# A decoder-layer kernel on one core: tiles 1 to 3 of the expert layer computed densely over all 16,384 experts, tiles 0 and 4 still by gathered rows

## The chip, the cores and the metric

The kernel runs on one core of a Trainium2 chip. The metric is the device time of one execution in microseconds. TensorE (PE), VectorE (DVE), ScalarE (ACT), GpSimd (POOL) and the DMA queues issued by SyncE (SP) and GpSimd run side by side and are ordered by semaphores. Everything is float32.

## The reference, cut to what matters

One inference step of one layer, for 512 prompt tokens and 64 sample tokens, with 2048 columns. After the mixer (latent attention beside gated linear attention) comes an expert layer in which each expert is one neuron, and then an embedding stage gated by a sigmoid.

```
q = (xb @ w["peer_w_q"]).reshape(PEER_BLOCK, PEER_HEADS, 2, PEER_DKEY // 2)
s1, s2 = ...                                # scores against two tables of 128 keys
...                                         # top 16 of each, top 16 of the 256 sums, expert e = i1 * 128 + i2
gate = jax.nn.softmax(top_s.astype(F32), -1)
act = jax.nn.gelu(jnp.einsum("td,thkd->thk", xb, w["peer_u"][e]).astype(F32), approximate=False)
coef = (gate * act).astype(xb.dtype)
return jnp.einsum("thk,thkd->td", coef, w["peer_v"][e])
```

Each token takes 8 heads x 16 = 128 experts; `peer_u` and `peer_v` have 16384 rows of 2048 floats each (134 MB each).

## The kernel before, in words

Tokens are tiled by 128: tiles 0 to 3 are the prompt, tile 4 (`PT`) the 64 sample tokens. `GROUPS = [[0], [1, 2], [3, 4]]` go through the mixer one after the other.

TensorE's program is one fixed order. For group 0 it is the norm transposes, the input projections `in0_0` and `in1_0` (`project`, L826), then `mixing(0)` interleaved with the input projection of group 1 (`ahead`, L1288). For the other groups it is `mixing(g)`: latent attention (and the sample's attention for tile 4), linear attention, `out{g}` (L826), the ffn norm's transposes (L798), `queries` (L1251) and the key scores (L1261). `in0_2` and `in1_2` stand between the scores of group 1 and `mixing(2)`. Then come the embedding passes `gate0`, `gate1` (`project`, L826, and `embed`, L848) and a sample embedding. `slabs` streams the weights as pieces of 1 MB into four slots of `W`.

VectorE's program has two parts. One is the chain: the steps of the mixer, `best_keys` (the top 16 keys) and `route` (the top 16 sums, expert numbers, gates), and the embedding, written as a generator `woven()`. The other is the gathered rows. For unit u (one head of one prompt tile; there are 36) each of its 16 experts costs two rows of 128 x 2048: `dot_products` (L1968) takes a row of `peer_u` for each token, and `weighted_sum` (L1993) a row of `peer_v`. That makes 576 + 576 rows. The list `ROWS_BEFORE` says how many rows have to be done before each step of the chain. `STEPS_BEFORE` does the same for the GELUs (L2485) of ScalarE, whose program is in order too.

```
            def row_taken():

                rows_taken[0] += 1
                while steps_taken[0] < len(ROWS_BEFORE) and ROWS_BEFORE[steps_taken[0]] <= rows_taken[0]:
                    step()
```

GpSimd issues an indirect DMA for each row (`gathers`, L2549, 1 MB each) into a ring of 8 slots, each as soon as its slot is free. It also issues the gathers of the cached pages, at the rows that `PAGES_BEFORE` names. `z_rows` (ScalarE) empties the banks of `in0_g` and `in1_g`; its first half for group 2 waits until `best_keys` of tiles 1 and 2 is done.

Of the kernel before, what the change touches and what calls it, by code (L numbers as in the profile page):

```python
# [20 lines left out]
ALU = mybir.AluOpType  # L21
# [6 lines left out]
P = 128  # L28
# [53 lines left out]
ROUTES = [r for g in GROUPS for t in g for r in ([(t, 0, 2), (t, 2, PH)] if t == g[0] else [(t, 0, PH)])]  # L82
# [48 lines left out]
RING = 8  # L131
TILE_OF = [t for t in range(T) for _ in range(FIRST_UNITS[t], FIRST_UNITS[t + 1])]
# [3 lines left out]
for _u in range(UNITS):  # L136
    GATHERS.append((_u, 0))
    if _u:
        GATHERS.append((_u - 1, 1))
GATHERS.append((UNITS - 1, 1))  # L140

PAGES_BEFORE = [395, 395, 395, 402, 404, 414, 414, 426, 428, 440, 440, 451, 452, 462, 467, 476]

ROWS_BEFORE = [
# [2480 lines left out]
```

## Time and profile before

| | |
|---|---|
| median of 3 runs | 4337.53 us (4334.4 to 4338.32) |
| profiled execution, span | 4331.6 us |
| VectorE busy | 3288.1 us (76%) |
| TensorE busy | 2254.9 us (52%) |
| GpSimd busy | 2201.2 us (51%) |
| DMA | 1599.51 MB, mean 369 GB/s |
| mean granted TensorE clock | 0.730 |

The profiled execution's span lies 5.9 us under the median of the runs. Every float32 matmul of the source shows as two TensorE records in the trace (1920 records of L826 for 960 matmuls), and every `dot_products` row as two VectorE records (the product with its sum, and the reading of the accumulator).

### The profile page before, as it was taken

To read this page: it belongs to the slowest core of one execution; us is meant where nothing else is said; L and a number is where in the kernel's file an instruction comes from. 1 tells how busy PE (TensorE), PEld (TensorE's weight loads), DVE (VectorE), ACT (ScalarE), POOL (GpSimd) and SP (SyncE) were. 2 spreads that over 40 slices of the span, in tenths; PEclk is the share of its full clock that TensorE was granted. 3 is DMA by queue.
4 is the path that set the end of the run, shared out by engine and by line. 5 is a ranking of instruction groups with operands and counts; after the bars stand their busy time and mean duration, and the time that the engine had idled before them with its cause. 6 is when DMAs were issued, how large, how long until landed. Compare 5 with 4: busy or idle time off the path is not lost.

```text
span 4331.6 us, 24058 instructions
## 1 busy us (share of the span) xinstructions
PE 2254.9 (52%) x8238; PEld 1342.1 (31%) x8238; DVE 3288.1 (76%) x3700; ACT 522.0 (12%) x1098; POOL 2201.2 (51%) x1216
## 2 busy tenths in 40 slices
PE   8999815425899492779942457710000920000755
PEld 4456403213475131367731222710000410000322
DVE  0130699997667998868889856699999699988673
ACT  2220112122002001212212010000001000001001
POOL 0000365744332556468775653345667368877441
PEclk9999956657999796767865678955555965555877
DMA  8658789988997999989999899988989999999996
GB/s 294 250 223 287 303 357 364 422 323 335 424 423 299 422 424 414 353 356 365 406 374 360 347 400 413 405 345 339 399 365 405 424 415 422 422 407 422 424 408 234
DMA packets 261153, 1599.51 MB, mean 369 GB/s; under 512 B 27763, under 2 KB 49459, under 8 KB 91750
## 3 DMA queue, kind: packets, MB, share of 16 engines
q0 software_dynamic: 176064, 1268.30, 72.0%
q1 hardware_dynamic: 83078, 320.64, 19.5%
q10 hardware_dynamic: 1888, 9.03, 0.5%
q8 instruction: 65, 1.06, 0.1%
q14 instruction: 58, 0.48, 0.0%
HBM read 1554.75 MB, written 42.56 MB: 369 GB/s over the span
## 4 chain that ended last, share of the span: by engine, by line
PE 31%; DVE 30%; POOL 16%; DMA 13%; issue 7%; ACT 2%; SPq 0%; DVEq 0%; ACTq 0%; POOLq 0%
POOL ring L2549 16%; PE bank L826 14%; DVE ring L1968 11%; DVE total L1993 9%; DMA ring<-in_peer_v,idx_all 5%; DMA ring<-in_peer_u,idx_all 5%; PE bank L1251 4%; PE bank L1288 3%; PE bank L929 1%; PE bank L891 1%; PE bank L800 1%; PE bank L1079 1%; DMA front<-in_cache_kv_latent,page_rows 1%; DVE front L1744 1%; PE bank L1093 1%
## 5 line engine op out<-in xcount | busy, mean ns | idle before, releaser
L1993 DVE SCALAR_TENSOR_TENSOR total<-ring,gate_all,total 128x2048 f32<-128x2048 f32 x571 | 1341.8, 2350 | 188.0 <-DMA ring<-in_peer_v,idx_all 164.5
L2549 POOL DMA_INDIRECT ring<-in_peer_u,idx_all x576 | 1062.2, 1844 | 795.7 <-DVE total L1993 359.1
L2549 POOL DMA_INDIRECT ring<-in_peer_v,idx_all x576 | 1072.2, 1861 | 711.9 <-DVE total L1993 376.3
L1968 DVE CUSTOM_DVE_ANT_0 ring<-ring,xrow 128x2048 f32<-128x2048 f32 x576 | 1297.5, 2287 | 169.4 <-DMA ring<-in_peer_u,idx_all 167.5
L826 PE MATMUL bank<-front 128*128 128x512 f32 (+3 forms) x1920 | 838.3, 594 | 68.9 <-ACT front L2115 64.6
L800 PE MATMUL bank<-inv_diag,front 128*128 128x128 f32 (+1 forms) x304 | 61.9, 391 | 1159.3 <-DVE inv_diag L1378 1102.2
L826 PEld LDWEIGHTS bank<-front 128*128 128x128 f32 (+1 forms) x1920 | 338.4, 181 | 558.5 <-issue 554.5
L800 PEld LDWEIGHTS bank<-inv_diag,front 128*128 128x128 f32 (+1 forms) x304 | 58.9, 299 | 1164.2 <-DVE inv_diag L1378 1098.2
L1251 PE MATMUL bank<-front 128*128 128x128 f32 (+2 forms) x1536 | 257.0, 329 | 20.5 <-DMA front<-in_peer_w_q 17.4
L1251 PEld LDWEIGHTS bank<-front 128*128 128x128 f32 x1536 | 239.8, 192 | 39.3 <-DMA front<-in_peer_w_q 20.3
L2574 POOL DMA_DIRECT2D ring<-in_w_in x12 | 10.7, 894 | 342.8 <-PE bank L1288 239.6
L1373 DVE RECIPROCAL st<-st 128x1 f32<-128x1 f32 (+1 forms) x20 | 3.2, 161 | 225.8 <-ACT st L2049 225.8
L1288 PE MATMUL bank<-ring 128*128 128x490 f32 x384 | 163.8, 574 | 2.1 <-ACT front L2115 2.1
L2485 ACT ACTIVATE dots<-dots 128x16 f32<-128x16 f32 x36 | 7.7, 215 | 804.2 <-DVE dots L1968 759.3
L913 PE MATMUL bank<-ident,front 128*128 128x128 f32 (+1 forms) x20 | 4.6, 380 | 170.9 <-DVE front L1426 99.4
L1288 PEld LDWEIGHTS bank<-ring 128*128 128x128 f32 x384 | 70.4, 190 | 74.7 <-issue 71.6
L1196 PE MATMUL bank<-front 128*128 128x128 f32 (+1 forms) x288 | 41.7, 314 | 93.0 <-DVE front L1695 81.9
L2501 POOL DMA_DIRECT2D xrow<-xn_dram x6 | 3.4, 573 | 163.1 <-DMA z_dram<-total 102.7
L1079 PE MATMUL bank<-ident,front 128*128 128x128 f32 x256 | 74.8, 395 | 7.4 <-DMA front<-in_cache_kv_latent,page_rows 5.8
L1575 DVE MAX8 front<-front 128x8 f32<-128x128 f32 (+1 forms) x80 | 19.2, 281 | 76.4 <-ACT front L2325 75.5
L1415 DVE TENSOR_TENSOR g_mla<-g_mla 128x128 f32<-128x128 f32 x1 | 0.3, 291 | 100.3 <-DMA g_mla<-in_qk_gain_q 100.3
L1119 PE MATMUL bank<-front 128*64 128x256 f32 x256 | 70.5, 444 | 6.9 <-ACT front L2357 6.9
(323 smaller groups left out, 2894.0 us busy)
## 6 DMA issues: line engine op xcount, KB each, us to landing
front<-in_w_in SPq DMA_DIRECT2D x64, 980.0 KB, 8.4
front<-in_w_out SPq DMA_DIRECT2D x48, 1024.0 KB, 9.1
front<-in_peer_w_q SPq DMA_DIRECT2D x48, 1024.0 KB, 13.3
front<-in_w_ple_gate SPq DMA_DIRECT2D x48, 1024.0 KB, 9.1
ring<-in_w_in POOLq DMA_DIRECT2D x12, 1960.0 KB, 10.5
front<-in_w_uq SPq DMA_DIRECT2D x6, 1536.0 KB, 10.7
ring<-in_peer_u,idx_all POOLq DMA_INDIRECT x576, 14.3
ring<-in_peer_v,idx_all POOLq DMA_INDIRECT x576, 16.0
```

The costliest lines, as they stand in the source:

```text
L800: mm = e.matmul(out, row, inv_diag[:R, :R], start=True, stop=True)
L826: mm = e.matmul(bank[4 * sl + c][:R, 0:ncol], XT[:, k, sl * P:sl * P + R], W[:, n % SLABS, c * ncol:(c + 1) * ncol], start=(k == 0), stop= ...
L891: mm = e.matmul(bank[c][:R, :], XT[:, k, 0:R], W[:, n % SLABS, c * BANK:(c + 1) * BANK], start=(k == 0), stop=False)
L929: mm = e.matmul(bank[j][:R, 0:2 * QK], cqT[:, slot(t), k, 0:R], wq[:, k, j * 2 * QK:(j + 1) * 2 * QK], start=(k == 0), stop=(k == 3))
L1079: e.transpose(bank[k][:, j * P:(j + 1) * P], latb[:, i, k * P:(k + 1) * P], ident[:, :])
L1093: mm = e.matmul(S, lt[0:ROPE, 2, j * P:(j + 1) * P], qrT[0:ROPE, b, :], start=False, stop=True)
L1119: e.matmul(bank[7][0:NS, 0:KVR], pTs[:, pg, :], latb[:, pg % HALF, :], start=(pg == 0), stop=False)
L1251: mm = e.matmul(bank[j][:, 0:ntok], W[:, n % SLABS, at:at + P], XT[:, k, 0:ntok], start=(k == 0), stop=(k == KD - 1))
L1288: mm = e.matmul(bank[6 + sl][:, 0:IN_BANK], xt[:, k, sl * P:(sl + 1) * P], chunk(n)[:, k % 8, :], start=(k == 0), stop=(k == KD - 1))
L1968: e.tensor_tensor_reduce(out=ring[:, b, :], in0=ring[:, b, :], in1=xrow[:, t % 2, :], scale=1.0, scalar=0.0, op0=ALU.mult, op1=ALU.add, ac ...
L1993: e.scalar_tensor_tensor(out=total, in0=ring[:, b, :], scalar=c1, in1=total, op0=ALU.mult, op1=ALU.add).then_inc(s("summed"), 1)
L2549: e.indirect_dma_start(out=ring[:, k % RING, :], out_offset=None, in_=a[("peer_u", "peer_v")[side]][0], in_offset=bass.IndirectOffsetOnAxi ...
```

## The change

Tiles 1, 2 and 3 no longer gather rows. Their route writes three rows of 128 picks per token (first key, second key, gate). `spread(j)` turns them into a table of gates: for each token, two one-hot matrices of 128 x 128 made by VectorE and one 128 x 128 matmul give the gate of every one of the 16384 experts; ScalarE copies these to a stage, and they are stored in `g_dram`. After `mixing(2)` TensorE goes through all experts for the 384 tokens in 32 blocks of 4 x 128 experts: `expert_scores` (4 x 16 matmuls with 384 moving columns), GELU on ScalarE, `weigh` on VectorE (times the gates), and `expert_sums` (4 x 3 x 4 matmuls with 512 moving columns), whose results VectorE adds to `acc`. Tile 0 (8 units) and tile 4 (4 units, two heads side by side on the partitions) keep their gathered rows: 384 in all, through a ring of 5 slots. The embedding passes are now `[[0], [1, 2], [3, 4]]`, all of them behind the dense pass and of one form; each but the first begins after the outputs of the one before are stored.

```diff
-PLE_GROUPS = [[0, 1], [2, 3], [4]]
+PLE_GROUPS = [[0], [1, 2], [3, 4]]
-UNITS = PH * PT + PH // 2
+GATHERED, DENSE = [0, PT], [1, 2, 3]
+UNITS = PH + PH // 2
+ND = P * len(DENSE)
+EB = 4
+NBLOCKS = ETILES // EB
+UNITS_V = 4 * len(DENSE)
+D_BUFS = 5
+V_BANKS = [2, 3, 6, 7]
-ROUTES = [r for g in GROUPS for t in g for r in ([(t, 0, 2), (t, 2, PH)] if t == g[0] else [(t, 0, PH)])]
+ROUTES = [(0, 0, 2), (0, 2, PH)] + [(t, 0, PH) for t in range(1, T)]
-RING = 8
+RING_SLOTS, RING = 8, 5
...
 ROWS_BEFORE = [
...
+    0, 0, 0, 0, 0, 0, 0, 0, 0, 0, 0, 0, 0, 0, 0, 0, 0, 0, 0, 0, 0, 0, 0, 0, 0, 0, 13, 13, 13, 13, 13, 13, 13,
...
```

The new list has 1207 entries (705 before). Its values at some places (counted from 0): entry 26 is 13 (17 before), entry 213 is 76 (168 before), entry 230 is 132, entry 409 is 148, entries 503 to 747 are 200, entry 748 is 204, entry 1163 is 383. The part that VectorE goes through:

```diff
             def woven():
                 yield from other_routes(0)
-                for g in range(1, len(GROUPS)):
-                    yield from mixer(g)
-                    yield from first_route(g)
-                    yield from other_routes(g)
-                for pg in range(2):
+                yield from mixer(1)
+                yield from first_route(1)
+                yield from other_routes(1)
+                yield from spread(0)
+                yield from spread(1)
+                yield from mixer(2)
+                yield from best_keys(PT - 1, 0, PH)
+                yield from route(PT - 1, 0, PH)
+                yield from spread(2)
+                yield from best_keys(PT, 0, PH)
+                yield from route(PT, 0, PH)
+                yield from experts()
+                for pg in range(len(PLE_GROUPS)):
                     yield from embedding(pg)
```

TensorE:

```diff
+                if g == LAST:
+                    for j in range(len(DENSE) - 1):
+                        now(spread(j))
...
+            turn_rows()
+            expert_scores(0)
+            expert_scores(1)
+            now(spread(len(DENSE) - 1))
+            for b in range(NBLOCKS):
+                expert_sums(b)
+                if b + 2 < NBLOCKS:
+                    expert_scores(b + 2)
...
+            def spread(j):
+
+                e.wait_ge(s("picks_ready"), j + 1)
+                for w in range(3):
+                    mm = e.transpose(bank[7][:, w * P:(w + 1) * P], picks[:, w, :], ident[:, :])
+                mm.then_inc(s("picksT_psum"), 1)
+                for q in range(G_GROUPS):
+                    n = j * G_GROUPS + q
+                    e.wait_ge(s("onehot_ready"), n + 1)
+                    if n >= 2:
+                        e.wait_ge(s("g_staged"), n - 1)
+                    for i in range(GROUP):
+                        mm = e.matmul(bank[4 + n % 2][:, i * P:(i + 1) * P], onehot[:, n % 2, 1, i, :], onehot[:, n % 2, 0, i, :],
+                                      start=True, stop=True)
+                    mm.then_inc(s("g_psum"), 1)
+                    yield
+                e.wait_ge(s("g_staged"), (j + 1) * G_GROUPS)
...
+            def expert_scores(b):
+
+                for i in range(EB):
+                    n, m = load_of("u", b, i), TURNS + EB * b + i
+                    e.wait_ge(d_sem(n), d_landed(n))
+                    e.wait_ge(s("dense_sb"), max(m - 1, TURNS))
+                    for k in range(KD):
+                        mm = e.matmul(bank[m % 2][:, 0:ND], d_bufs[d_buf(n)][:, k * P:(k + 1) * P], XD[:, k, :],
+                                      start=(k == 0), stop=(k == KD - 1))
+                    mm.then_inc(s("dense_psum"), 1)
+
+            def expert_sums(b):
+
+                e.wait_ge(s("c_ready"), b + 1)
                 for c in range(4):
...
+                    n = load_of("v", b, c)
+                    e.wait_ge(d_sem(n), d_landed(n))
+                    for sl in range(len(DENSE)):
+                        u = UNITS_V * b + len(DENSE) * c + sl
+                        if u >= len(V_BANKS):
+                            e.wait_ge(s("v_added"), u - len(V_BANKS) + 1)
+                        for i in range(EB):
+                            mm = e.matmul(bank[V_BANKS[u % len(V_BANKS)]][:, :], CT[b % 2][:, i, sl * P:(sl + 1) * P],
+                                          d_bufs[d_buf(n)][:, i * BANK:(i + 1) * BANK], start=(i == 0), stop=(i == EB - 1))
+                        mm.then_inc(s("v_psum"), 1)
```

VectorE:

```diff
+            def spread(j):
...
+                    for i in range(GROUP):
+                        t = GROUP * q + i
+                        e.tensor_scalar(onehot[:, n % 2, 0, i, :], iota[:, :], picksT[:, 0, t:t + 1], picksT[:, 2, t:t + 1],
+                                        ALU.is_equal, ALU.mult)
+                        ins = e.tensor_scalar(onehot[:, n % 2, 1, i, :], iota[:, :], picksT[:, 1, t:t + 1], None, ALU.is_equal)
+                    ins.then_inc(s("onehot_ready"), 1)
...
+            def weigh(b):
+
+                yield
+                e.wait_ge(s("dense_sb"), TURNS + EB * (b + 1))
+                e.wait_ge(s(f"pair_landed{b % 2}"), 16 * (H_GLA // 2 + b // 2 + 1))
+                ct = CT[b % 2].rearrange("p i (c n) -> p i c n", n=CHUNK)
+                e.tensor_tensor(ct, ct, GB[b % 2].rearrange("p c (i n) -> p i c n", i=EB), ALU.mult).then_inc(s("c_ready"), 1)
+
+            def add_sums(b):
+
+                for u in range(UNITS_V):
...
+                    e.wait_ge(s("v_psum"), n + 1)
...
+                        e.tensor_tensor(to, to, turned, ALU.add).then_inc(s("v_added"), 1)
+
+            def experts():
+
+                yield from weigh(0)
+                for b in range(NBLOCKS):
+                    if b + 1 < NBLOCKS:
+                        yield from weigh(b + 1)
+                    yield from add_sums(b)
+                yield
```

SyncE (each load is 1 MB into one of 5 buffers, the first 15 of them into only 2; `gates(b)` reads 0.8 MB of gates for a block):

```diff
+            turned_rows()
+            expert_columns(0)
+            expert_columns(1)
             e.wait_ge(s("route_ready"), len(ROUTES))
...
             e.wait_ge(s("sample_spread"), 32)
+            for b in range(NBLOCKS):
+                gates(b)
+                if b >= 2:
+                    expert_columns(b)
+                if b >= 1:
+                    expert_rows(b - 1)
+            expert_rows(NBLOCKS - 1)
             for pg in range(len(PLE_GROUPS)):
                 embedding_loads(pg)
```

## Rows read from the trace of the kernel before

**Rows 1.** The stages: PE, PEld, DVE, ACT, POOL busy, clock, DMA share, GB/s.

```profile
0.00:541.00 541.00, 504.86 (x1839) 284.22 (x1839) 129.57 (x342) 99.58 (x226) 57.05 (x49) 0.99 0.75 271
541.00:1057.00 516.00, 174.82 (x642) 116.98 (x642) 482.13 (x546) 109.70 (x225) 304.46 (x155) 0.61 0.88 357
1057.00:1324.00 267.00, 242.91 (x880) 161.93 (x880) 170.81 (x139) 27.10 (x55) 79.68 (x63) 0.96 0.99 409
1324.00:1637.00 313.00, 238.85 (x576) 92.72 (x576) 291.49 (x553) 24.00 (x59) 156.50 (x90) 0.86 0.95 392
1637.00:1860.00 223.00, 92.61 (x284) 47.36 (x284) 192.86 (x209) 45.52 (x92) 129.02 (x67) 0.64 0.95 379
1860.00:2170.00 310.00, 294.30 (x1643) 242.60 (x1643) 245.54 (x206) 66.58 (x126) 225.18 (x113) 0.75 0.93 375
2170.00:2552.00 382.00, 125.91 (x574) 90.40 (x573) 319.17 (x343) 55.78 (x113) 242.76 (x115) 0.60 0.93 367
2552.00:2832.00 280.00, 226.81 (x880) 139.61 (x880) 188.87 (x137) 22.60 (x52) 118.19 (x80) 0.92 1.00 408
2832.00:3348.00 516.00, 0.00 (x0) 0.00 (x0) 509.44 (x717) 13.57 (x21) 305.07 (x178) 0.50 0.92 368
```

**Rows 2.** Groups by line: busy, mean ns, idle before and its releasers.

```profile
L1993 DVE SCALAR_TENSOR_TENSOR total<-ring,gate_all,total 128x2048 f32<-128x2048 f32 x571 | 1341.8, 2350 | 188.0 <-DMA ring<-in_peer_v,idx_all 164.5 <-DVE front L1744 1.1 <-DVE total L1993 0.4
L1968 DVE CUSTOM_DVE_ANT_0 ring<-ring,xrow 128x2048 f32<-128x2048 f32 x576 | 1297.5, 2287 | 169.4 <-DMA ring<-in_peer_u,idx_all 167.5 <-DVE gate_all L1869 0.2 <-DVE front L1744 0.2
...
L826 PEld LDWEIGHTS bank<-front 128*128 128x128 f32 (+1 forms) x1920 | 338.4, 181 | 558.5 <-issue 554.5 <-ACT front L2115 1.4 <-ACT front L2394 1.4
...
L1902 DVE TENSOR_TENSOR front<-front,bank 128x512 f32<-128x512 f32 (+1 forms) x20 | 13.6, 680 | 54.5 <-ACT front L2410 50.8 <-PE bank L848 3.7
...
L1378 DVE TENSOR_SCALAR inv_diag<-ident,st 128x128 f32<-128x128 f32 (+1 forms) x14 | 4.1, 290 | 0.5
```

**Rows 3.** TensorE's timeline, merged: start, length, [idle before].

```profile
401.53 14.45 PE L1251 MATMUL bank<-front 128*128 128x128 f32 x128
...
1260.21 55.49 PE L1251 MATMUL bank<-front 128*128 128x256 f32 x256 [0.61 <-ACT front L2319]
...
1522.92 113.08 PE L826 MATMUL bank<-front 128*128 128x490 f32 x256 [63.84 <-ACT front L2115]
...
2775.19 5.47 PE L1251 MATMUL bank<-front 128*128 128x192 f32 x32 [1.63 <-DMA front<-in_peer_w_q]
...
4028.09 6.17 PE L800 MATMUL bank<-inv_diag,front 128*128 128x128 f32 x32 [23.94 <-DVE inv_diag L1378]
...
4036.75 110.14 PE L826 MATMUL bank<-front 128*128 128x512 f32 x256 [0.46 <-ACT front L2394]
```

**Rows 4.** L1968 alone in the same stages (two records a row).

```profile
541.00:1057.00 516.00, 179.06 (x160) 0.61 0.88 357
...
1637.00:1860.00 223.00, 73.05 (x66) 0.64 0.95 379
...
2170.00:2552.00 382.00, 113.58 (x102) 0.60 0.93 367
...
2832.00:3348.00 516.00, 192.62 (x174) 0.50 0.92 368
```

**Rows 5.** L1993 alone in the same stages.

```profile
541.00:1057.00 516.00, 173.25 (x74) 0.61 0.88 357
...
1637.00:1860.00 223.00, 81.58 (x35) 0.64 0.95 379
...
2170.00:2552.00 382.00, 134.81 (x58) 0.60 0.93 367
...
2832.00:3348.00 516.00, 204.46 (x87) 0.50 0.92 368
```

**Rows 6.** The page: DMA issues, KB each, us to landing.

```profile
front<-in_w_ple_gate SPq DMA_DIRECT2D x48, 1024.0 KB, 9.1
...
ring<-in_peer_v,idx_all POOLq DMA_INDIRECT x576, 16.0
```

More of the change, by code:

```diff
@@ L220, in constants @@
     c["which_page"] = (i[:, None] // HALF == np.arange(N_PAGES)[None, :]).astype(np.float32)
-    c["iota16"] = np.tile(np.arange(TOPK, dtype=np.float32), (P, 1))
+    c["iota"] = np.tile(np.arange(NKEY, dtype=np.float32), (P, 1))
     return c
@@ L322, in slab_landed @@
         def slab_landed(n):
-            return 16 * (n // SLABS + 1 + (n >= PASSES[f"out{AHEAD}"]))
+            dense = sum(d_buf(m) == n % SLABS for m in range(DENSE_LOADS)) if n >= PASSES["gate0"] else 0
+            return 16 * (n // SLABS + 1 + (n >= PASSES[f"out{AHEAD}"]) + dense)
         def z_stage(sl, blk):
@@ L485, in pages_landed @@
         def pages_landed(u):
-            return 16 * sum(2 - v % 2 for v in range(u % PAGE_BUFS, u + 1, PAGE_BUFS))
+            ahead = 2 * AHEAD_RING // AHEAD_BUFS if u % PAGE_BUFS < AHEAD_BUFS else 0
+            return 16 * (ahead + sum(2 - v % 2 for v in range(u % PAGE_BUFS, u + 1, PAGE_BUFS)))
         def first_slot(u, side):
@@ L1346, in _ @@
                 embed(pg)
-            sample_embedding()
         @block.vector
@@ L1885, in embedding @@
                 nt = len(tiles)
-                if pg < 2:
+                for sl, t in enumerate(tiles):
                     yield
+                    if t in DENSE:
+                        i = DENSE.index(t)
+                        e.wait_ge(s("rows_loaded"), ROWS_IN["ffn", LAST] + 16 * sum(x in DENSE for g in PLE_GROUPS[:pg + 1] for x in g))
+                        e.wait_ge(s("v_added"), UNITS_V * NBLOCKS + i)
+                        e.tensor_tensor(H[:, sl, :], H[:, sl, :], acc[i], ALU.add).then_inc(s("v_added"), 1)
+                    if t == PT:
+                        xr = xrow[0:NS, XR[PT], :]
+                        e.wait_ge(s("summed"), UNITS * TOPK)
+                        e.wait_ge(s("h_loaded"), 32)
+                        link(e.tensor_tensor(H[:NS, sl, :], xr, total[0:NS], ALU.add))
+                        e.wait_ge(s("sample_back"), 16)
+                        e.tensor_tensor(H[:NS, sl, :], H[:NS, sl, :], ring[0:NS, 0, :], ALU.add).then_inc(s("peer_done"), 1)
+                yield
                 yield from norm_rows("ple", tiles)
@@ L1909, in first_route @@
                     yield from norm_rows("x", GROUPS[g + 1])
-                yield from route(first, 0, 2)
+                if g == 0:
+                    yield from route(first, 0, 2)
             def other_routes(g):
@@ L1914, in other_routes @@
                 yield from best_keys(first, 2, PH)
-                yield from route(first, 2, PH)
+                yield from route(first, 0 if g else 2, PH)
                 for t in GROUPS[g][1:]:
@@ new lines, in turned_rows, with expert_gelus @@
+            def turned_rows():
+                for m in range(TURNS):
+                    yield
+                    e.wait_ge(s("dense_psum"), m + 1)
+                    e.copy(XD[:, m % 4 * 4:m % 4 * 4 + 4, m // 4 * P:(m // 4 + 1) * P], four(bank[m % 2])).then_inc(s("dense_sb"), 1)
+            def expert_gelus(b):
+                for i in range(EB):
+                    m = TURNS + EB * b + i
+                    yield
+                    e.wait_ge(s("dense_psum"), m + 1)
+                    if b >= 2 and i == 0:
+                        e.wait_ge(s("v_psum"), UNITS_V * (b - 1))
+                    e.activation(CT[b % 2][:, i, :], bank[m % 2][:, 0:ND], ACT.Gelu).then_inc(s("dense_sb"), 1)
@@ L2386, in embedding, with summed @@
             def embedding(pg):
                 tiles = PLE_GROUPS[pg]
-                nt = len(tiles)
-                if pg < 2:
-                    yield from norm_squares("ple", tiles, lambda t: e.wait_ge(s("rows_loaded"), ROWS_IN["ffn", LAST] + 16 * (tiles[-1] + 1)))
+                def summed(t):
+                    if t in DENSE:
+                        e.wait_ge(s("v_added"), UNITS_V * NBLOCKS + DENSE.index(t) + 1)
+                    else:
+                        e.wait_ge(s("peer_done"), 1 + (t == PT))
@@ L2391, in embedding @@
+                if pg == 0:
+                    yield
+                    e.wait_ge(s("v_psum"), UNITS_V * NBLOCKS)
+                yield from norm_squares("ple", tiles, summed)
                 for sl, t in enumerate(tiles):
@@ L2423, in first_route @@
                     yield from rows_in(g + 1)
-                yield from route(GROUPS[g][0], 0, 2)
+                if g == 0:
+                    yield from route(GROUPS[g][0], 0, 2)
             def other_routes(g):
-                yield from route(GROUPS[g][0], 2, PH)
+                yield from route(GROUPS[g][0], 0 if g else 2, PH)
                 if g < LAST and g + 1 != AHEAD:
```

462 lines of the change are left out of this document (271 added, 191 removed), and 84 rows, old and new, of the table ROWS_BEFORE.

## The prediction

> **What bounds the kernel now.** First the stages [rows 1], which show who is busy when. VectorE is near full in all stretches in which TensorE is not (482 of 516 us from 541 on, 509 of 516 from 2832 on, where TensorE does nothing at a clock of 0.50). Then the groups by line [rows 2]: the gathered rows fill it, 1342 + 1298 + 46 us (the 576 accumulator reads) of its 3288. They also wait 165 + 168 us for their transfers, with DMA at 0.86 to 1.01 of its share [rows 1]. So the bound is the gathering, through VectorE and nearly as much through DMA. TensorE has 2255 us of work in a span of 4332 and is no bound. Removing 768 of 1152 gathered rows takes out some 1790 us of VectorE. The question is what TensorE gets in return.
>
> **The dense pass, part by part.** The price of a float32 matmul at the full granted clock: 256 records of 512 columns take 110.14 us [rows 3], 0.430 us a record, so 0.861 us a matmul. The 256-column records of L1251 take 55.49 / 256 = 0.217 us and the 128-column ones 14.45 / 128 = 0.113 us [rows 3]. The cost is linear in columns, 0.84 ns a column and a few ns, and 384 columns come to 0.324 us a record, 0.648 us a matmul.
> `expert_scores`: 32 x 4 x 16 = 2048 matmuls x 0.648 = 1327 us. `expert_sums`: 32 x 48 = 1536 x 0.861 = 1323 us. Together 2650 us, in which TensorE can do nothing else, and which cannot begin before `mixing(2)` and the queries are done: its program is in order. This alone is more than half of the present span.
>
> The weight loads: each record has its own, of 181 ns on average [rows 2], shorter than either record. The 128-column records follow each other every 0.113 us, with loads and all [rows 3]: the load lies beside the matmul before it, and I add nothing. The Trainium skill speaks against that. "TensorE: Matmul & The Clock Gate", Part 3, "The mechanism", says that a weight load overlaps with matmuls in flight only when its row group differs, and the section on LDWEIGHTS gives one load as 128 columns / 1.2 GHz = 107 ns. By that the 7168 records would cost an estimated 765 us more; the spacing in the trace disagrees.
>
> What the others must do in these 2650 us: VectorE 384 sums x 0.68 (by L1902, from PSUM, 512 columns [rows 2]) = 261, 32 `weigh` x 1.7 (1536 columns; between L1902's 0.68 for 512 and L1968's 2.29 for 2048 [rows 2]) = 54, and the 184 rows that are left after entry 748 (200 taken of 384) x 2.32 = 427; 742 in all, hidden. The loads are 268 MB, 184 rows of 1 MB and 50 MB of gates: some 500 MB, 190 GB/s, against up to 409 in the stages of before [rows 1]. A buffer lasts 10.4 us and one load takes 9.1 us to land under the present traffic [rows 6]; with five buffers it is hidden, with two (the first 15 loads) barely. TensorE waits for VectorE only after 4 banks of 3.45 us, a row holds VectorE for 2.3 us: hidden as long as the row has landed. I put 20 us for such stalls (0 to 100).
>
> **Ahead of the dense pass.** Stages of before, less their gathered rows. Rows counted as half the records of L1968 plus those of L1993 [rows 4, 5].
> (a) To 541: unchanged, 541.
> (b) 541 to 1057, `mixing(1)`: 80 + 74 = 154 rows in 352 us, 2.29 each; the new list puts 76 - 13 = 63 there. Were all 91 rows fewer on the path, 516 - 208 = 308. Were there no overlap of the engines at all, TensorE 175, ScalarE 110 and VectorE's own 482 - 352 = 130 make 415. The rows that stay mostly lie beside other work: 355.
> (c) out, ffn norm and queries, 1057 to 1324: TensorE is busy 243 of 267; 265.
> (d) `in0_2`, `in1_2`, 1324 to 1637: 313, less the 64 us in which `in1_2` waits for the emptying of the banks [rows 3], that is, for rows of VectorE ahead of `best_keys`; these are gone, and `best_keys` and `route` of tiles 1 and 2 (56 us each, see f) end before `in0_2` does or soon after. 249.
> (e) New, and alone on TensorE's path: `spread(0)`, `spread(1)`, which stand ahead of `mixing(2)` on all engines. A group of four tokens is 8 one-hots on VectorE (0.29 us at most each by L1378 [rows 2], so 2.3), 8 matmul records (0.113 us at the full clock [rows 3], twice that at half: 0.9 to 1.8) and a copy, in a double buffer. Bounds 0.9 and 2.7 us, taken 2.2, near L1378: x 32 = 70 a tile, 140 for two (58 to 174).
> (f) `mixing(2)`: 1637 to 1860 has 68 rows, some 35 stay (the list has 52 from entry 409 to 503, all ahead of linear attention): between 223 - 75 = 148 and 93 + 46 + 38 = 177 without overlap, 165. 1860 to 2170, the sample's attention, has TensorE at 294 of 310 already, clock 0.75: 300 (220 if that work ran at full clock). 2170 to 2552 has 109 rows in 248 us and keeps none: between 134 and 126 + 56 + 71 = 253, where the chain passes from engine to engine: 220. Sum 685 (502 to 740).
> (g) out, ffn norm and queries of group 2, 280: the waits for weights of 1.63 us a piece in the queries [rows 3] and the gaps at the norm shrink without gathers: 254.
> Sum: 541 + 355 + 265 + 249 + 140 + 685 + 254 = 2489 us to the end of the key scores; before it was 2832. Taking two thirds of the rows out shortens this part by 340 us only, since half of it was TensorE's own work.
>
> **Inside and behind.** Transposing three tiles to `XD` (96 records, three loads): 25. Before `expert_sums(0)` stand `spread(2)`, 70, and then the route of tile 4. From 2832 to 3348 VectorE's work without rows is 509 - 193 - 204 = 112 us for two tiles [rows 1, 4, 5], so 56 for one, then two transfers one behind the other and `weigh(0)`, some 24: 80. The dense part is 25 + 2650 + 70 + 80 + 20 = 2845: it ends at 5334.
> The three embedding passes now lie behind it in a row, two of them full, each waiting for the output of the one before. A full one is 110 of L826 [rows 3] and 14 for 32 records more of 0.43, a half one 55 + 7; ahead of each come the loads of the sums, norm and transposes (6.2 us a tile [rows 3]) and behind each the gating and the store, some 40 a pass in all. 102 + 164 + 164 less 26 for what overlaps: 404 (370 to 450). Before, two of the three were hidden behind rows.
> Sum: 2489 + 2845 + 404 = 5738. The span of before lay 6 us under the median, so **5745 us**, 32% more than 4337.5.
>
> **A check from below.** TensorE's old work shrinks at most by the clock. The nine stages' 1901 us, each times its clock, are 1609, and the other 354 at least 177. With 2650 that is 4436, over 4337 before any wait.
>
> **The rivals.**
> A, the forecast: 0.78.
> B, the front shrinks to its lower bounds (b 308, f 502, e 58): 312 us less, 5430. For it: VectorE holds the chain in gaps of 40 us. Against: TensorE and ScalarE keep their own latencies. 0.08.
> C, ScalarE's program order couples the remaining rows to the pass. A GELU for a unit's dots stands between GELUs of expert tiles; while ScalarE waits for VectorE's dots, TensorE runs out of its two banks, and a late hand-over costs up to one half of a block, 41 us. For 5 hand-overs of units 7 to 11: +205, and with rows landing late (16 us from issue [rows 6] against 10 us of banks) for one in four of 184 rows at 6 us, +276: 6230. For it: all queues are in order. Against: the list spaces the rows at about six a block. 0.08.
> D, the weight loads are not hidden: 7168 x 0.181 us [rows 2] = 1297 more, 7040. The 0.113 us spacing speaks against it. 0.02. This is the case that the skill's rule above would make, there with 765.
> E, the clock is not held at 1.00 through the pass. The piece of 110 us of L826 [rows 3] ran at the full clock, none is longer. At half clock throughout +2650; in a quarter of it +660: 6400. 0.02.
> F, the other sign: the pass needs one record a matmul, not two, with nothing else changed: 1325 us, total 4420, still slower; it decides at 4337 - (5745 - 2650) = 1242 us, 47% of the sum above. A quarter of the price would give 3760. Every float32 matmul in the trace shows two records, which speaks against it: 0.01.
> G, no net change: 0.01, the same mechanism at that very point.
> Whether the last 56 rows of tile 0 wait for the pass changes little: 56 x 2.3 = 130 us of VectorE, hidden there, and at most 130 of (f) otherwise.
>
> **Range.** Down to 5480: half of B (156), the lower ends of tail (34) and stalls (20), and 55 inside. Up to 5980: the upper ends of b, e and f (149), stalls 55 more, tail 30. C to G and part of B lie outside, about 0.2 with what A itself may miss. What a measurement of this kernel can tell from no change is 0.2%: faster 0.01, same 0.01, slower 0.98.
>
> **What would show it.** TensorE near 4900 us busy at a clock near 1.00 in the pass; score matmuls at 0.324 us a record and sums at 0.431; VectorE down to about 2050 us; the dense part from about 2490 to 5330; embedding as a tail of 400 us with TensorE idle between its passes; DMA at some 190 GB/s. The prediction is wrong if TensorE's records are spaced otherwise, if gaps before `expert_sums` or `expert_scores` add up to over 100 us, or if the key scores of group 2 end outside 2200 to 2700.

## The result, and the profile after

The changed kernel takes 5723.81 us (median of 4 runs, 5722.15 to 5729.4) where the kernel before takes 4337.92 us (4334.4 to 4338.57) in the same comparison: 1.3196 times as long [1.3177, 1.3215]. The forecast was 5745 us. The profiled execution has a span of 5722.3 us at a mean granted clock of 0.921.

The page of the changed kernel: busy time of each engine, the shares of the chain that ended last, two groups by line, and the DMA totals.

```profile
PE 5005.8 (87%) x16199; PEld 2798.0 (49%) x16199; DVE 2024.6 (35%) x3672; ACT 650.3 (11%) x1282; POOL 547.8 (10%) x438
...
PE 82%; DVE 10%; DMA 3%; ACT 2%; issue 2%; SPq 0%; POOL 0%; DVEq 0%; ACTq 0%; POOLq 0%
...
L1063 PE MATMUL bank<-front 128*128 128x512 f32 x2424 | 1047.6, 592 | 0.0
...
L2104 DVE TENSOR_TENSOR ring<-ring,bank 128x512 f32<-128x512 f32 x248 | 170.5, 687 | 361.4 <-PE bank L1063 361.4
...
DMA packets 288604, 1105.60 MB, mean 193 GB/s; under 512 B 118515, under 2 KB 140339, under 8 KB 182630
```

The bound has changed engines. VectorE has 1263 us less to do than before and now waits for TensorE's banks (361 us ahead of L2104 alone). TensorE was busy for 52% of the time and is now for 87%, and it makes up 82% of the chain. DMA moves 193 GB/s instead of 369. The mean of 592 ns of L1063 is that of records that overlap; the time from one record's start to the next one's (their spacing, below) is the price.

The stages of the changed kernel (columns as in [rows 1]), cut at the ends of the prediction's steps (a) to (g), then the transposing with the scores of blocks 0 and 1, `spread(2)` with the wait behind it, the dense pass from the first sums on, and the tail. One cut is 10 us off: `spread(1)` ends at 1587, not 1577, so that (e) is 130 us and (f) 668.

```profile
0.00:541.00 541.00, 502.48 (x1839) 284.05 (x1839) 124.27 (x335) 96.94 (x223) 48.27 (x43) 0.99 0.73 263
541.00:934.00 393.00, 174.16 (x644) 118.31 (x645) 284.02 (x410) 106.32 (x222) 111.32 (x67) 0.64 0.63 236
934.00:1200.00 266.00, 243.10 (x879) 161.74 (x877) 119.86 (x115) 23.53 (x48) 63.11 (x49) 0.96 0.86 346
1200.00:1457.00 257.00, 237.28 (x576) 91.87 (x576) 119.88 (x414) 25.36 (x61) 10.47 (x5) 0.95 0.44 152
1457.00:1577.00 120.00, 70.75 (x433) 60.74 (x434) 113.33 (x444) 55.55 (x55) 10.01 (x6) 0.87 0.55 210
1577.00:2255.00 678.00, 511.48 (x2587) 382.77 (x2587) 311.35 (x519) 160.62 (x319) 113.57 (x86) 0.74 0.48 174
2255.00:2497.00 242.00, 225.55 (x883) 140.85 (x884) 11.07 (x40) 20.50 (x46) 0.00 (x0) 0.95 0.45 150
2497.00:2600.00 103.00, 91.51 (x305) 54.55 (x304) 50.63 (x184) 12.65 (x22) 0.00 (x0) 0.97 0.27 92
2600.00:2745.00 145.00, 39.29 (x261) 32.94 (x260) 130.70 (x484) 35.41 (x36) 9.39 (x5) 0.71 0.32 117
2745.00:5311.00 2566.00, 2560.32 (x6912) 1314.26 (x6911) 718.29 (x680) 61.81 (x127) 181.63 (x179) 1.00 0.53 182
5311.00:5722.00 411.00, 349.90 (x890) 155.94 (x890) 41.15 (x56) 51.61 (x126) 0.00 (x0) 0.93 0.45 160
```

Up to 2497, where the key scores of group 2 end, the kernel is 335 us ahead of before (2832 there). Behind that point before needed 1500 us for everything; here it is 3225 us, of which the pass from the first sums on takes 2566. The two differences, 1725 and -335, make the 1390 us between the spans.

TensorE's timeline, merged: start, length, [idle before]. The first sums, a later block's scores and sums, and the two full embedding passes with the transposes ahead of the second:

```profile
2744.70 12.35 PE L1063 MATMUL bank<-ring,front 128*128 128x512 f32 x24 [84.09 <-DMA ring<-in_peer_v_t]
...
5186.59 41.44 PE L1048 MATMUL bank<-front 128*128 128x384 f32 x128
...
5238.17 41.36 PE L1063 MATMUL bank<-front 128*128 128x512 f32 x96
...
5422.48 110.13 PE L979 MATMUL bank<-front 128*128 128x512 f32 x256 [0.46 <-ACT front L2681]
...
5564.92 4.46 PE L953 MATMUL bank<-inv_diag,front 128*128 128x128 f32 x24 [17.55 <-DVE inv_diag L1548]
...
5583.80 117.59 PE L979 MATMUL bank<-front 128*128 128x512 f32 x256 [0.35 <-ACT front L2681]
```

A block is 128 records of 384 columns in 41.44 us (0.324 us each) and 96 of 512 columns in 41.36 us (0.431 us each), with no gap between them. The one large gap is the 84.09 us ahead of the first sums.

### The profile page after: what moved, and what is told of

It is laid out like the page before. It is cut to its first block, busy times and chain, and to the rows that moved or that the text cites. A ratio compares the mean times of both kernels' runs of the same rounds, so it can differ in the third digit from the quotient of the medians.

```text
span 5722.3 us, 39835 instructions
## 1 busy us (share of the span) xinstructions
PE 5005.8 (87%) x16199; PEld 2798.0 (49%) x16199; DVE 2024.6 (35%) x3672; ACT 650.3 (11%) x1282; POOL 547.8 (10%) x438
## 2 busy tenths in 40 slices
DMA packets 288604, 1105.60 MB, mean 193 GB/s; under 512 B 118515, under 2 KB 140339, under 8 KB 182630
## 4 chain that ended last, share of the span: by engine, by line
PE 82%; DVE 10%; DMA 3%; ACT 2%; issue 2%; SPq 0%; POOL 0%; DVEq 0%; ACTq 0%; POOLq 0%
PE bank L1063 23%; PE bank L1048 23%; PE bank L979 16%; PE bank L1414 4%; PE bank L1451 2%; DVE xrow L2079 2%; DVE xrow L2081 1%; PE bank L1282 1%; PE bank L953 1%; PE bank L1092 1%; PE bank L1242 1%; PE bank L1256 1%; PE bank L1254 1%; DVE total L2244 1%; PE bank L1001 1%
## 5 line engine op out<-in xcount | busy, mean ns | idle before, releaser
L1063 PE MATMUL bank<-front 128*128 128x512 f32 x2424 | 1047.6, 592 | 0.0
L1048 PE MATMUL bank<-front 128*128 128x384 f32 x3200 | 1041.1, 487 | 5.1 <-DMA front<-in_peer_u_t 5.1
L1048 PEld LDWEIGHTS bank<-front 128*128 128x128 f32 x3200 | 608.7, 190 | 435.3 <-issue 12.4
L1063 PEld LDWEIGHTS bank<-front 128*128 128x128 f32 x2424 | 460.6, 190 | 574.6 <-issue 568.0
L2825 POOL DMA_INDIRECT ring<-in_peer_v,idx_all x192 | 254.8, 1327 | 2677.1 <-DVE total L2244 2108.0
L2219 DVE CUSTOM_DVE_ANT_0 ring<-ring,xrow 128x2048 f32<-128x2048 f32 x192 | 437.1, 2286 | 78.6 <-DMA ring<-in_peer_u,idx_all 78.0
L2244 DVE SCALAR_TENSOR_TENSOR total<-ring,gate_all,total 128x2048 f32<-128x2048 f32 x190 | 446.3, 2349 | 34.2 <-DMA ring<-in_peer_v,idx_all 31.7
L2825 POOL DMA_INDIRECT ring<-in_peer_u,idx_all x192 | 244.2, 1272 | 1518.0 <-DVE dots L2219 1147.2
L1063 PE MATMUL bank<-ring,front 128*128 128x512 f32 x648 | 284.4, 595 | 84.1 <-DMA ring<-in_peer_v_t 84.1
L1048 PE MATMUL bank<-front,ring 128*128 128x384 f32 x896 | 295.9, 489 | 8.4 <-ACT front L2663 7.6
L2104 DVE TENSOR_TENSOR ring<-ring,bank 128x512 f32<-128x512 f32 x248 | 170.5, 687 | 361.4 <-PE bank L1063 361.4
L1414 PEld LDWEIGHTS bank<-front 128*128 128x128 f32 x1536 | 241.0, 192 | 18.4 <-issue 3.6
L1063 PEld LDWEIGHTS bank<-ring,front 128*128 128x128 f32 x648 | 123.7, 191 | 238.6 <-issue 237.0
L1048 PEld LDWEIGHTS bank<-front,ring 128*128 128x128 f32 x896 | 171.2, 191 | 129.7 <-issue 13.1
```

Source lines behind the costliest of these rows:

```text
L1048: mm = e.matmul(bank[m % 2][:, 0:ND], d_bufs[d_buf(n)][:, k * P:(k + 1) * P], XD[:, k, :], start=(k == 0), stop=(k == KD - 1))
L1063: mm = e.matmul(bank[V_BANKS[u % len(V_BANKS)]][:, :], CT[b % 2][:, i, sl * P:(sl + 1) * P], d_bufs[d_buf(n)][:, i * BANK:(i + 1) * BANK], ...
L1414: mm = e.matmul(bank[j][:, 0:ntok], W[:, n % SLABS, at:at + P], XT[:, k, 0:ntok], start=(k == 0), stop=(k == KD - 1))
L2104: e.tensor_tensor(to, to, turned, ALU.add).then_inc(s("v_added"), 1)
L2219: e.tensor_tensor_reduce(out=ring[:, b, :], in0=ring[:, b, :], in1=xrow[:, XR[t], :], scale=1.0, scalar=0.0, op0=ALU.mult, op1=ALU.add, ac ...
L2244: e.scalar_tensor_tensor(out=total, in0=ring[:, b, :], scalar=c1, in1=total, op0=ALU.mult, op1=ALU.add).then_inc(s("summed"), 1)
```

## The experiments

In the kernels whose names begin with `bf_`, the dense pass works on bfloat16 values, in `bf_scores` only its scores. Of the experts' weights it takes the upper 16 bits of each float32 word, cut off and read in place as every second half-word. The tokens and the coefficients are rounded to bfloat16 by the engine that writes them, and lie packed. All other work stays float32. Times are medians; ratios are to the kernel before, with the 95% interval.

| kernel | us | ratio | lowest to highest |
|---|---|---|---|
| changed kernel | 5723.8 | 1.3196 [1.3177, 1.3215] | 5722.2 to 5729.4 |
| `bf_scores` | 4761.4 | 1.0983 [1.0963, 1.1003] | 4755.7 to 4774.6 |
| `bf_both` | 4302.7 | 0.9922 [0.99, 0.9944] | 4299.3 to 4317.5 |
| `rows_in_pass` | 5596.4 | 1.2899 [1.2882, 1.2917] | 5595.1 to 5600.0 |
| `route4_first` | 5677.6 | 1.3089 [1.3071, 1.3107] | 5674.9 to 5684.4 |
| `early56` | 5819.9 | 1.3421 [1.3402, 1.3439] | 5806.9 to 5828.0 |
| `loads_first` | 5669.7 | 1.3072 [1.3054, 1.309] | 5667.6 to 5677.9 |
| `f32_best` | 5540.2 | 1.2773 [1.2755, 1.279] | 5533.0 to 5546.3 |
| `out56` | 5841.2 | 1.3463 [1.3444, 1.3481] | 5838.0 to 5841.9 |
| `bf_best` | 4255.6 | 0.9811 [0.9795, 0.9827] | 4245.5 to 4265.6 |
| `bf_out56` | 4283.7 | 0.9856 [0.9835, 0.9877] | 4262.9 to 4287.0 |
| `bf_gates_once` (reads the gates of 2 blocks of 32) | 4171.3 | 0.9614 [0.9599, 0.9628] | 4168.1 to 4177.1 |
| `bf_rows_in_pass` | 4681.7 | 1.0799 [1.0782, 1.0815] | 4677.6 to 4689.9 |

### Is it the price of the records? `bf_scores` and `bf_both`

```diff
+        def high(ap, n):
+            return ap.bitcast(BF).rearrange("p (n two) -> p n two", two=2)[:, 0:n, 1]
-                        mm = e.matmul(bank[m % 2][:, 0:ND], d_bufs[d_buf(n)][:, k * P:(k + 1) * P], XD[:, k, :],
+                        mm = e.matmul(bank[m % 2][:, 0:ND], high(d_bufs[d_buf(n)], D)[:, k * P:(k + 1) * P], XDb[:, k, :],
```

`XDb` is the same copy by ScalarE, written as bfloat16. `bf_both` does the same to the sums (`CTb`, written by `weigh`, and the upper halves of the rows as moving data). The first text below, on `bf_scores`, was written behind the second: its "the same" is what the second describes.

> The same for the scores alone; the sums stay float32. TensorE theory: 2048 x (0.647 - 0.162) = 993 us less, 4730, since a block then takes 10.4 + 41.3 us for 8 MB, which the loads can follow. If the weight loads of 0.19 us a record set the pace of the scores: 2048 x 0.19 = 389 us for them, 4790. If loads of 1 MB cannot keep up inside the 10.4 us of a block's scores: up to 10 us a block more, 5050.

> The dense pass with both products taken on bfloat16 values: for the experts' weights the upper halves of the float32 words (cut off, not rounded), for the tokens and the coefficients values rounded to bfloat16 by the engine that writes them. This leaves out the lower halves of the operands in tiles 1 to 3. Loads, sums, waits and rows stay. Theory 1 (TensorE's record count is the price of the pass): one record a matmul, 2048 x 0.162 + 1536 x 0.215 = 662 us for 2650, total 3740. Theory 2 (the pass then meets the DMA): 268 MB of weights, 184 rows of 1 MB and 50 MB of gates at some 420 GB/s are 1195 us, total 4270. Theory 3 (the weight loads do not shrink, 0.19 us a record): 3584 x 0.19 = 681 us, no different from theory 1 in time. VectorE's 718 us in the pass are a floor too. I expect theory 2, 4150 to 4400.

Measured: `bf_scores` 962 us less than the changed kernel, `bf_both` 1421 us less. TensorE's timeline of `bf_scores`, then its pass from the first sums on:

```profile
3010.08 2.76 PE L1056 MATMUL bank<-front 128*128 128x384 bf16 x16
...
3072.08 41.36 PE L1071 MATMUL bank<-front 128*128 128x512 f32 x96
```

```profile
2699.00:4342.00 1643.00, 1635.68 (x4992) 771.98 (x4992) 718.26 (x680) 61.69 (x127) 181.57 (x179) 1.00 0.79 285
```

A matmul is one record now, and 16 of them follow every 2.60 us, 0.1625 us each, a quarter of the float32 pair. The sums beside them are unchanged. The pass fell by 923 us with VectorE's work, its row list and the loads as they were: 30 of the 32 blocks have their scores within it, and 30 x 64 x (0.648 - 0.1625) is 932. So the records of the scores set their share of its length.

In `bf_both` a second limit comes up. Its pass, and two groups of its waits (total idle, count, longest):

```profile
2708.00:3887.00 1179.00, 779.73 (x3456) 342.19 (x3454) 680.80 (x676) 61.43 (x127) 182.87 (x178) 0.89 1.03 396
```

```profile
ACT front L2673 <- PE bank L1056: 988.6, 120, 43.1
...
PE bank L1056 <- DMA front<-in_peer_u_t: 150.4, 61, 16.7
```

TensorE is busy for 780 of 1179 us, and the DMA engines are full at 396 GB/s. The crossing that the change needs lies there: the transfers allow a pass of about 1180 us with these rows in it, and the kernel is then 0.8% faster than before (0.6 to 1.0%).

### Are rows in the pass free, and what do they cost ahead? `rows_in_pass`, `early56`, `out56`

`rows_in_pass` takes no row before the pass and all 384 within it; each GELU of a unit stands behind that of a block of the pass.

```diff
-PAGES_BEFORE = [167, 167, 167, 171, ...]
+PAGES_BEFORE = [5] * 16
-ROWS_BEFORE = [...]
+ROWS_BEFORE = [0] * 748 + [int(i * 383 / 416) for i in range(416)] + [384] * 43
+            GELU_BEHIND = {0: 2, 1: 3, 2: 6, 3: 9, 4: 11, 5: 14, 6: 17, 7: 19, 8: 23, 9: 25, 10: 27, 11: 30}
```

> All 384 gathered rows are taken within the dense pass, spread evenly over its 32 blocks (12 a block instead of 6), none ahead of it but the first. What I hold (rows in the pass are hidden; ahead of it they lie half beside other work): the pass stays at 2566 us, the stage of mixing(1) falls from 393 to some 335 and that of mixing(2) from 668 to some 650, total 5640 to 5670. Rival B (all rows ahead are on the path): 63 + 56 rows at 2.29 us, 250 us less, 5470. Rival C (the rows couple ScalarE's and VectorE's order to TensorE): 200 rows more in the pass cost at least 100 us there, total 5750 or more.

Its first and second mixing stage, and its pass:

```profile
541.00:860.00 319.00, 170.57 (x642) 113.93 (x642) 130.33 (x288) 98.99 (x214) 0.00 (x0) 0.67 0.21 76
...
1490.00:2139.00 649.00, 506.80 (x2521) 377.61 (x2520) 157.97 (x358) 147.97 (x305) 23.46 (x25) 0.74 0.23 80
...
2616.00:5184.00 2568.00, 2561.62 (x6912) 1314.56 (x6910) 1167.77 (x1000) 63.66 (x134) 361.61 (x382) 1.00 0.73 266
```

The pass holds more than twice the rows (361.6 us of GpSimd's issues instead of 181.6) and lasts 2568 us instead of 2566. `mixing(1)` lost 74 us with its 66 rows, 1.1 us a row. Without any row it takes 319 us, which is more than the forecast's lower bound of 308 with 63 rows still in it. In all the kernel takes 127 us less. Beside the 74 us, `mixing(2)` gave 19 (668 to 649), and the gap ahead of the first sums, in which the list has four rows, 12.5 (84.09 to 71.56); the rest lies in small parts around `in0_2` and the `spread`s.

`early56` does the opposite of what the change does with tile 0's last 56 rows: it spreads them over linear attention of group 2.

```diff
-# ROWS_BEFORE[503:748]: 200 throughout
+# ROWS_BEFORE[503:608]: 200 rising evenly to 256; [608:748]: 256
-# STEPS_BEFORE[7]: as in the changed kernel
+# STEPS_BEFORE[7] = 360
```

The GELU of unit 7 moves with its rows, to step 360 of ScalarE's chain.

> Undoes the part of the change in its title: the last 56 rows of tile 0 are taken ahead of the dense pass, one every other step in the linear attention of mixing(2), and the GELU of unit 7 goes there with them. By what the 63 rows of mixing(1) cost (74 us), 56 rows cost 50 to 65 us on the path: 5780. If they lie wholly beside other work (the view that what is hidden costs nothing): 5724. If each is on the path with its full 2.29 us: 128 us, 5850. If rows inside the pass cost anything there (rival C), part of that comes back.

It is 96 us slower. `out2` begins at 2336 instead of 2255. The pass, with 56 rows fewer (124 issues instead of 179), does not become shorter:

```profile
2827.00:5391.00 2564.00, 2559.06 (x6910) 1314.05 (x6911) 603.40 (x610) 61.06 (x125) 123.97 (x124) 1.00 0.48 161
```

So 56 rows cost 82 us by the profiled executions and 96 by the medians, 1.5 to 1.7 us each, and nothing in the pass.

`out56` was to put them beside `out2` and the queries, where VectorE is idle:

```diff
+rows[609], rows[610] = 237, 242
+rows[611] = rows[612] = 245
+rows[613:748] = [256] * 135
+# STEPS_BEFORE[7] = 382
```

> The same 56 rows as in early56 ahead of the pass, but 37 to 45 of them while TensorE is in out2 and the rest while it is in the queries of group 2, where VectorE has 11 us of work in 242 us. If a row costs only where the chain waits for VectorE: no change from the changed kernel, 5724 (5715 to 5735). If a row ahead of the pass costs wherever it stands (as the 1.7 us each of early56): 5820.

It is 117 us slower than the changed kernel, and the cause is the placing. VectorE's timeline, and TensorE's:

```profile
2394.83 0.16 DVE L1490 RECIPROCAL st<-st 128x1 f32<-128x1 f32 x1 [138.12 <-ACT st L2234]
2395.03 19.07 DVE L2188 SCALAR_TENSOR_TENSOR total<-ring,gate_all,total 128x2048 f32<-128x2048 f32 x8
```

```profile
2488.66 3.76 PE L895 MATMUL bank<-ident,front 128*128 128x128 f32 x16 [100.07 <-DVE front L1498]
...
2513.61 2.27 PE L895 MATMUL bank<-ident,front 64*128 64x64 f32 x16 [21.19 <-DVE front L1498]
```

Step 608 is the reciprocal of the ffn norm, which waits 138 us for the norm's sum, that is, for the end of `out2`. Every row listed behind it ran after `out2`, with TensorE waiting for the norm: 2.1 us a row, nearly the full 2.3. So this run does not say what the rows cost under `out2`; a list one step earlier was not run. That rows under `out` can be free is seen at group 1: the stage of out, ffn norm and queries is 266 us in the changed kernel with 120 us of VectorE's work, and in `rows_in_pass`, without the rows, 267:

```profile
860.00:1127.00 267.00, 246.86 (x893) 165.24 (x894) 11.31 (x40) 25.33 (x53) 0.00 (x0) 0.95 0.42 147
```

### The 84 us ahead of the first sums: `route4_first`, `loads_first`, `f32_best`

```diff
                 yield from mixer(2)
                 yield from best_keys(PT - 1, 0, PH)
                 yield from route(PT - 1, 0, PH)
-                yield from spread(2)
                 yield from best_keys(PT, 0, PH)
                 yield from route(PT, 0, PH)
+                yield from spread(2)
                 yield from experts()
```

> The route of tile 4 stands ahead of spread(2) instead of behind it, on VectorE and ScalarE. If the 84 us before the first expert_sums are the route of tile 4 (56 us) with the transfers behind it: the route now runs while TensorE still has scores, and some 40 to 50 us go, total 5680. If they are the load of the first weights, or the gates' transfer: no change, 5724.

46 us less: the route of tile 4 now lies under the first two blocks' scores, all but some 9 us for which `spread(2)` waits. What is left, on TensorE, and SyncE's queue in that gap:

```profile
2697.29 12.09 PE L1063 MATMUL bank<-ring,front 128*128 128x512 f32 x24 [27.97 <-DMA ring<-in_peer_v_t]
```

```profile
2674.39 10.44 SPq L888 DMA_DIRECT2D front<-g_dram  x2
...
2684.87 7.81 SPq L878 DMA_DIRECT2D ring<-in_peer_v_t  x1
```

The trace puts the wait down to the rows' load. It stands behind the two gate loads, which must wait for the last `spread`. `loads_first` issues two of the row loads ahead of them:

```diff
+            expert_rows(0, (0, 1))
             e.wait_ge(s("route_ready"), len(ROUTES))
...
-                    expert_rows(b - 1)
+                    expert_rows(b - 1, None if b > 1 else (2, 3))
```

> Tile 4's route ahead of spread(2) as in route4_first, and the first two loads of expert weights for expert_sums(0) are issued ahead of the gates of blocks 0 and 1 on SyncE's queue. If the 28 us that were left before the first sums there are the load that stands behind 2 x 3072 small pieces on the queue: some 10 to 15 us go, 5665. If they are the gates' own transfer and weigh(0): no change from route4_first, 5678.

The gap fell by 5.1 us, to the one below, and the medians differ by 8 us with ranges that meet. So the rows' load was not what held TensorE in the main, though the wait named it: it came last by a little.

```profile
2696.08 12.03 PE L1064 MATMUL bank<-ring,front 128*128 128x512 f32 x24 [22.87 <-issue]
```

VectorE's timeline shows what makes up the 23 us that are left:

```profile
2694.22 1.76 DVE L2092 TENSOR_TENSOR front<-front 128x1536 f32<-128x1536 f32 x1 [12.79 <-DMA front<-g_dram]
```

This is `weigh(0)`. It begins when the gates have landed, 16 us after SyncE issued their load at 2678.27, and the first sums follow it.

`f32_best` puts `rows_in_pass`, `route4_first` and `loads_first` together.

> All rows in the pass, tile 4's route ahead of spread(2) and the first loads ahead of the gates, everything in float32. If the three gains are in different places and add up: 5596 - 46 - 12 = 5538. If the rows moved into the pass made room that the route also uses: down to 5550 to 5560 only.

5540.2 us: the gains add up to 184 us. This is the best float32 version found of the dense layer, 28% over the kernel before. The gap ahead of the first sums has shrunk once more, from 22.87 us:

```profile
2555.55 13.45 PE L1008 MATMUL bank<-ring,front 128*128 128x512 f32 x24 [12.94 <-issue]
```

Here `weigh(0)` begins at 2553.69, 6 us after its load was issued. With no row ahead of the pass the gates land 10 us sooner; which of the rows' effects does this (their gathers beside the load, or their turns on VectorE) was not tested.

### What stands behind the cheap pass: `bf_best`, `bf_out56`, `bf_gates_once`, `bf_rows_in_pass`

`bf_best` is `bf_both` with `loads_first`, `route4_first` and `early56`; `bf_out56` has `out56` in the place of `early56`. `bf_gates_once` is `bf_out56` with the gates of only the first two blocks loaded, so that the other 30 blocks are weighed with those. `bf_rows_in_pass` is `bf_both` with the list of `rows_in_pass`.

> The bfloat16 pass of bf_both (tiles 1 to 3 with the upper halves of the weights and rounded tokens and coefficients), with early56, the route of tile 4 ahead of spread(2) and the first loads first. If DMA bounds that pass at 397 GB/s, each of the 56 rows (1.05 MB) that leaves it saves 2.6 us, 148 in all, and costs about 1 us ahead of it; with 55 us from the gap before the sums: 4303 - 148 + 55 - 55 = 4155. If TensorE or VectorE bounds it: the rows only cost, 4303 + 55 - 55 = 4303 or more.

> The bfloat16 pass of bf_best with the 56 rows under out2 and the queries instead of in the linear attention. The pass keeps 128 rows, as there. If those rows are free now: 4256 - 85 = 4170. If they are not: 4256.

> As bf_out56, but the gates of only the first two blocks are read, and the other 30 blocks are weighed with these (so the sums of tiles 1 to 3 have other coefficients from there on). It takes 30 x 0.79 MB in pieces of 256 bytes out of the pass. If bytes set the DMA's time: 24 MB at 0.4 MB/us, 60 us less than bf_out56. If the pieces cost more than their bytes (a gates load takes 8.1 us to land where 1 MB in 8 KB pieces takes 4.8): 30 x 5 to 6 us, 150 to 190 us less. If TensorE or VectorE is the bound by then: less than 60.

> The bfloat16 pass of bf_both with all 384 gathered rows in it, as rows_in_pass in float32. If DMA bounds this pass: 205 rows more at 2.6 us are 535 us more in the pass, and 128 us less ahead of it (what rows_in_pass gained): 4303 + 535 - 128 = 4710. If the pass were still bound by TensorE: 4175.

The passes of `bf_best`, `bf_out56`, `bf_gates_once` and `bf_rows_in_pass`, one view of each:

```profile
2787.00:3837.00 1050.00, 745.46 (x3456) 340.34 (x3456) 574.10 (x609) 61.00 (x126) 125.29 (x124) 0.91 1.03 392
```

```profile
2815.00:3868.00 1053.00, 740.38 (x3423) 339.50 (x3456) 573.04 (x608) 60.97 (x125) 125.24 (x124) 0.91 1.03 391
```

```profile
2809.00:3758.00 949.00, 736.06 (x3424) 339.69 (x3456) 573.80 (x608) 61.08 (x125) 125.65 (x124) 0.93 1.00 409
```

```profile
2575.00:4255.00 1680.00, 906.16 (x3415) 354.58 (x3445) 1132.01 (x990) 62.71 (x133) 385.11 (x381) 0.68 1.03 405
```

All four are full on DMA, and the pass goes by what is to be moved. 56 rows fewer took 129 us off the 1179 of `bf_both` (2.3 each), 204 more put 501 on (2.5 each). The list of rows is worth -127 us in the float32 kernel and +379 in the bfloat16 one: the same edit, with the other engine as the bound.

`bf_best` came out 100 us over the expected 4155. TensorE's timeline shows where: the end of the key scores in `bf_both` and in `bf_best`, then in `bf_best` the start of `spread(2)` and of the first sums.

```profile
2490.13 7.48 PE L1432 MATMUL bank<-keysT,front 128*128 128x128 f32 x64 [0.41 <-ACT front L2569]
```

```profile
2579.93 7.47 PE L1377 MATMUL bank<-keysT,front 128*128 128x128 f32 x64 [0.41 <-ACT front L2514]
...
2701.52 3.88 PE L973 MATMUL bank<-xrow 128*128 128x128 f32 x16 [49.88 <-DVE xrow L2034]
...
2787.20 4.87 PE L1016 MATMUL bank<-ring,front 128*128 128x512 bf16 x12 [27.96 <-issue]
```

The 56 rows cost 90 us ahead of the pass, where 55 were expected, and the pass was 19 longer. The largest part is the third: the 55 us expected from the gap did not come. From the key scores to the first sums it is 210 us in `bf_both` and 200 in `bf_best`, 10 less. In float32 the scores of blocks 0 and 1 take 83 us of TensorE and cover tile 4's route; in bfloat16 their records take a quarter of that, so `spread(2)` waits 50 us for VectorE, which is still in the route.

`bf_out56` is 28 us slower than `bf_best`, so those rows were not free: they stand behind the norm as in `out56`. `bf_gates_once` came out between its two expectations, 112 us under `bf_out56` and not 60 or 150 to 190. Without 30 gate loads of 0.79 MB its pass is 104 us shorter than that of `bf_out56`, 3.5 us a load. The edit removes one more thing: with the loads goes SyncE's wait for `weigh` ahead of each, which stands before the weight loads on the same queue, and TensorE's longest wait for `in_peer_u_t` falls from 14.2 to 5.1 us. How much of the 104 us is that order and how much the small pieces was not tested; that DMA is full in both passes speaks for the pieces.

`bf_best` is the fastest complete one, 1.9% under the kernel before (1.7 to 2.1%), but only with the dense layer in bfloat16.

## Why the prediction was right, point by point

**The price of the pass.** 0.324 and 0.431 us a record, 2650 us in all, came from pieces of 256, 512 and 128 columns in the trace of before [rows 3] and held for its 7168 records. From 2745 to 5311 the pass is 2566 us where the forecast's terms leave 2567 and 20 of stalls; the stalls did not appear, since VectorE's 718 us (742 forecast) and 182 GB/s (190) stayed far from their limits. `bf_scores` showed it for the scores: at a quarter of their price the pass shrank by what their records had taken (923 us of 932).

**The weight loads (rival D)** lie under the matmuls: 6911 loads with 1314 us of busy time add nothing to records that are spaced by their columns alone. The Trainium skill's rule that the prediction names ("TensorE: Matmul & The Clock Gate", Part 3, "The mechanism": overlap only when the row group differs) would have them add time; the trace disagrees, 0.324 us a record for 384 columns where one load alone is 0.19. The prediction left out that the same section also has loads pulled ahead when they go to the background weight buffer; that would fit the trace, but no run here shows such a buffer.

**The order of ScalarE (rival C)** was tested beyond the change: `rows_in_pass` has twice the rows, evenly spaced, and its pass is 2 us longer. That an uneven list would stall TensorE, as the case says, was not tested. **The clock (rival E)** was granted at 1.00 for all 2566 us. **The other sign (rival F)**: two records a matmul stood; at a quarter of the price (`bf_both`, 4303) the sign did turn, but the time was not the 3760 of that case, since at 1180 us DMA becomes the bound. The case had left out DMA.

**The front (rival B).** Forecast and measured, us:

| step | forecast | measured |
|---|---|---|
| (a) to 541 | 541 | 541 |
| (b) `mixing(1)` | 355 | 393 |
| (c) out, norm, queries 1 | 265 | 266 |
| (d) `in0_2`, `in1_2` | 249 | 257 |
| (e) `spread(0)`, `spread(1)` | 140 | 130 |
| (f) `mixing(2)` | 685 | 668 |
| (g) out, norm, queries 2 | 254 | 242 |
| end of the key scores | 2489 | 2497 |
| turning, scores 0 and 1 | 108 | 103 |
| `spread(2)` | 70 | 60 |
| route 4, transfers, `weigh(0)` | 80 | 84 |
| sums and scores up to the end, stalls | 2587 | 2566 |
| embedding | 404 | 411 |

The largest miss is (b), +38: the forecast put the 63 rows that stay mostly beside other work, 355 us where the stage without any row takes 319, and `rows_in_pass` shows that they cost 74 us. (d) added 8 and (e), (f) and (g) together missed by -39, so that the sum to the key scores is off by 8 only because the misses cancel: that it came so near is luck. In (e) a group took 1.81 us, set by VectorE's 8 one-hots as supposed; their records, of 0.37 and 0.31 us, overlap, and a pair begins every 0.45 us. The 70 us for `spread(2)` and the 80 for what follows it were right in size; `route4_first` adds that most of tile 4's route, 46 us of them, need not stand on the path. The sign for TensorE (near 4900 us busy) read 5006: the forecast counted the old work and the pass, and left out the matmuls of `spread` and of the transposing.

**The last 56 rows.** "Changes little, at most 130 us": hidden in the pass, and 96 us dearer in the linear attention (`early56`). With the pass bound by TensorE the rows of both mixing stages are best placed in it; those under out, norm and queries of group 1 cost nothing in either place.

## What to carry to other kernels

Work from the bottleneck moved to another engine must be priced by the spacing of that engine's own records in the trace, and here a float32 matmul is two records with about four times the time of a bfloat16 one (0.648 against 0.1625 us at 384 columns). Gathering 1 MB a row costs 2.3 us of VectorE and, where DMA is full, 2.3 to 2.5 us of DMA, so the dense form pays only when its records are cheap; here the crossing lay between 1643 us (still 9.8% slower) and 1179 us of pass. Where side work is put depends on which engine bounds the stage it lands in: test the same list again after the bound has moved.

## What the runs showed of the hardware that was not expected

- Weights read as every second half-word of float32 tiles cost nothing that shows: with packed moving data the records of 384 columns follow every 0.1625 us, 2.36 columns a nanosecond. Where the moving data are read that way too (the sums), a record of 512 columns takes 0.227 us, from the 12 records between the two lines below of `bf_both`. That is 2.26 columns a nanosecond, and 5% more than half of the float32 record's 0.431.

```profile
3102.24 2.88 PE L1071 MATMUL bank<-ring,front 128*128 128x512 bf16 x12
3104.96 1.97 PE L1071 MATMUL bank<-front 128*128 128x512 bf16 x8
```

- `bf_gates_once` has 92,640 fewer packets under 512 bytes than `bf_out56` (25,875 against 118,515) and 23.6 MB less; its pass is 104 us shorter. By bytes alone, at 400 GB/s, it would be 59. So the small pieces cost up to 1.8 times their bytes in a pass that is full on DMA; part of it can be the order on SyncE's queue.
- The granted clock was 1.00 for 2566 us in which TensorE was busy for 2560, and 0.68 in the pass of `bf_rows_in_pass`, where it was busy for 906 of 1680 us.
